# Six extra one-row products among the first 24 projection products of TensorE

**Profiler page.** The page is one execution under the profiler, slowest core; times in us unless marked ns, Lnnn a source line. Parts: engine busy times, 40 slices in busy tenths (PEclk is TensorE's granted clock), DMA queues, the critical chain, the costliest instruction groups (busy, mean ns, idle before and its releaser), DMA issues.

```text
span 821.9 us, 6911 instructions; the slowest of 8 cores (816.7 to 821.9 us)
## 1 busy us (share of the span) xinstructions
PE 687.2 (84%) x2968; PEld 307.9 (37%) x2968; DVE 214.9 (26%) x309; ACT 112.7 (14%) x172; POOL 55.1 (7%) x58
## 2 busy tenths in 40 slices
PE   7999999999988999899965697696676687686777
PEld 6777335666733334453321222222222222222222
DVE  3676846986671021210010000000000000000002
ACT  5233213360102311010010100000000000000002
POOL 2622040120000000010000000000000000000000
PEclk9999999999999999999989887878989887988889
DMA  8999999997999999999999999999999999999995
GB/s 275 326 340 341 344 338 338 346 335 236 317 345 338 345 335 342 346 345 329 354 347 338 339 344 344 340 345 342 343 340 340 344 343 339 346 342 343 343 335 185
DMA packets 25690, 273.26 MB, mean 332 GB/s; under 512 B 3191, under 2 KB 3240, under 8 KB 5308
## 3 DMA queue, kind: packets, MB, share of 16 engines
q1 hardware_dynamic: 24288, 267.82, 95.7%
q0 software_dynamic: 1088, 4.79, 1.9%
q10 hardware_dynamic: 284, 0.21, 0.1%
HBM read 272.55 MB, written 0.26 MB: 332 GB/s over the span
## 4 chain that ended last, share of the span: by engine, by line
DMA 38%; PE 30%; DVE 1%; issue 0%; ACT 0%
DMA quad<-weight_quads 34%; PE ps L559 14%; PE ps L548 11%; DMA slot<-weights 4%; PE ps L919 2%; PE ps L959 1%; PE ps L1009 1%; PE ps L781 1%; PE ps L771 1%; DVE xs L1621 0%; DVE qk_t L1662 0%; PE ps L978 0%; PE ps L731 0%; PE ps L758 0%; PE ps L739 0%
## 5 line engine op out<-in xcount | busy, mean ns | idle before, releaser
L559 PE MATMUL ps<-quad,xf_t 128*64 128x512 f32 x704 | 185.0, 680 | 72.6 <-DMA quad<-weight_quads 72.6
L559 PEld LDWEIGHTS ps<-quad,xf_t 128*64 128x64 f32 x704 | 56.7, 155 | 192.5 <-issue 149.4
L548 PE MATMUL ps<-quad,h_ff 128*64 128x512 f32 x288 | 81.2, 727 | 38.8 <-DMA quad<-weight_quads 38.8
L601 PE MATMUL ps<-x_tok,slot 128*128 128x256 f32 x496 | 110.3, 381 | 0.0
L601 PEld LDWEIGHTS ps<-x_tok,slot 128*128 128x128 f32 x496 | 93.5, 190 | 19.1 <-issue 7.0
L1717 DVE TENSOR_TENSOR ffn_product<-ps,par 128x384 f32<-128x384 f32 x11 | 6.1, 558 | 225.1 <-PE ps L1009 225.1
L548 PEld LDWEIGHTS ps<-quad,h_ff 128*64 128x64 f32 x288 | 27.0, 167 | 93.0 <-issue 93.0
L1274 ACT ACTIVATE gate_val<-ps,rstd_masked 128x512 f32<-128x512 f32 x11 | 7.6, 689 | 359.4 <-PE ps L559 359.4
L1728 DVE TENSOR_TENSOR h_ff<-ps,gate_silu 128x128 f32<-128x128 f32 x11 | 3.2, 294 | 141.3 <-ACT gate_silu L1280 141.3
L548 PE MATMUL ps<-slot,y_t 128*64 128x512 f32 x128 | 30.5, 619 | 0.4 <-DVE y_t L1498 0.4
L548 PE MATMUL ps<-slot,xg_t 128*64 128x512 f32 x128 | 29.2, 598 | 0.0
(11 more groups left out here) (221 smaller groups left out, 573.9 us busy)
## 6 DMA issues: line engine op xcount, KB each, us to landing
slot<-weights SPq DMA_DIRECT2D x126, 1024.0 KB, 19.6
quad<-weight_quads SPq DMA_DIRECT2D x31, 4096.0 KB, 27.9
mem_sb<-mem_n POOLq DMA_DIRECT2D x1, 2048.0 KB, 15.1
slot<-weights SPq DMA_DIRECT2D x3, 512.0 KB, 36.5
x_tok<-x_rest_t SPq DMA_DIRECT2D x1, 1536.0 KB, 15.4
skip_sb<-skip POOLq DMA_DIRECT2D x4, 256.0 KB, 8.2
w_filt_sb<-w_filt POOLq DMA_DIRECT2D x3, 256.0 KB, 12.2
x_tok<-x_first_t SPq DMA_DIRECT2D x1, 512.0 KB, 9.8
```

Of the source, the lines that this page charges most:

```text
L548: mm = pe.matmul(ps[rows(g), banks + b, :], stationary, w[:, c:c + HALF], start=start, stop=stop)
L559: mm = pe.matmul(ps[rows(g), bank, :], stationaries(k, g), w[:, c:c + HALF], start=start and k == 0, stop=stop and k == 1)
L601: mm = pe.matmul(ps[:, bank + t // 2, (t % 2) * S:(t % 2 + 1) * S], w[:, c:c + P], xg_all[:, 4 * q + k, :], start=(q == 0 and k == 0 and t ...
```

**Old kernel.**

| what | value |
|---|---|
| time, median of 2 | 823.15 us (822.5 to 823.8) |
| profiled execution, its time | 823.74 us |
| profiled execution, its span | 821.9 us |
| spans of the 8 cores | 816.7 to 821.9 us |
| PE busy | 687.2 us (84%) |
| DVE, ACT, POOL busy | 26%, 14%, 7% |
| DMA moved | 273.26 MB, mean 332 GB/s |
| mean granted TensorE clock of the slowest core | 0.928 |

**Computes.**

```python
h = rms_norm(x, g_mix); p = h @ w_in          # (256, 2048) @ (2048, 5120)
y_conf = conformer_conv_group(p[..., :2048])  # GLU, depthwise conv of 31 taps, LayerNorm, swish
k2 = hyena_filters(...)                       # features -> sin-MLP of three layers -> decay -> normalised
y_hyena = hyena_group(p[..., 2048:], ...)     # short conv, then twice: gate * FFT convolution with k2
x = x + concat([y_conf, y_hyena]) @ w_out
x = x + cross_attention(rms_norm(x), rms_norm(mem), w_q, w_k, w_v, w_o)
x = x + conv_glu_ffn(rms_norm(x), w_ffn_up, ..., w_ffn_down)
return rms_norm(x, g_final)
```

**Modification.** A product of one row (`ones[0:1, :]` on both sides, 128 columns out) is put ahead of the products number 4, 8, 12, 16, 20 and 24 of `project`, counted from 0. It writes the first 128 columns of bank 7 of PSUM, starting and ending its own sum; bank 7 is written afresh by `filter_taps(0)` before anyone reads it. Ahead of the first product TensorE also waits for the three memsets of GpSimd that set the constants, `ones` among them.

```diff
@@ -580,6 +581,12 @@
+            count = [0]
+
+            def quiet_product():
+
+                pe.matmul(ps[:, 7, 0:P], ones[0:1, :], ones[0:1, :], start=True, stop=True)
+
             def project(e, q):
 
                 bank = PROJ_BANK[e]
@@ -597,6 +604,9 @@
                 def multiply_piece(w, k_first, k_last, k_from=0):
                     for t in range(4):
                         for k in range(k_first, k_last):
+                            if count[0] % 4 == 0 and 0 < count[0] <= 24:
+                                quiet_product()
+                            count[0] += 1
                             c = (k - k_from) * HALF + t * P
                             mm = pe.matmul(ps[:, bank + t // 2, (t % 2) * S:(t % 2 + 1) * S], w[:, c:c + P],
                                            xg_all[:, 4 * q + k, :], start=(q == 0 and k == 0 and t % 2 == 0),
@@ -605,6 +615,7 @@
 
                 if e == 0 and q == 0:
 
+                    pe.wait_ge(constants_set, 3)
                     pe.wait_ge(first_landed, 16)
                     pe.wait_ge(gained, 1)
                     multiply_piece(first_sb[:, GAIN_COLS + S:], 0, 1)
```

**Forecast.** It took gapless TensorE early and the weight DMA from 407 us as bounds. Six products add 1.3 us without the switch, 2.4 us with it; 1.7 us was taken: 823.15 + 1.7 = 824.8 us, range 822.4 to 827.0 us.

**Outcome.** The kernel now needs 0.53% more time.

With the six added products the kernel takes 828.18 us against 823.35 us before, a ratio of 1.0053 (1.0036 to 1.0070): 0.53% or 4.4 us slower, within 2%, but above the range of 822.4 to 827.0 us. Some executions are slow because the cores of one die or of both show a lower granted clock, on one chip of the experiments nearly all; the ratio is that of the fast ones alone, so it gives 4.4 us where the two medians lie 4.8 us apart. The profiled execution took 827.08 us with a span of 825.1 us on its slowest core, now core 2 (the cores lie between 821.0 and 825.1 us).

A forecast was written before the change was run, and what follows sets the result against it.

The forecast's parts named there:

- within 2%: Whole kernel: time within 2% of before, chance 0.96; faster by over 2% 0.01, slower by over 2% 0.03.
- the place where the delay would arrive: At about 200 us, where DMA share falls to 0.57, the weight stream stands still longer by most of TensorE's delay.
- The cost of one added product: On TensorE among the projection products: 0.22 us by columns plus 0.17 us if the height switch costs, 0.39 us.
- Partly swallowed by the backlog: Early weight stream's backlog takes the delay at first; most of it stays, 1.7 us likeliest; if later backlog swallows it, nothing.
- The slow start: Rival at TensorE's first products: one-row products keep it slow over some 50 products, 16 us more, about 841 us; chance 0.03.

**Why the prediction was wrong: two terms too small.**

The kernel became 4.4 us slower (0.53%), with 1.7 us forecast. The direction, "within 2%", and the place where the delay would arrive were right; the size of the delay and the share of it that reaches the end were not.

**The main cause.** Each one-row product makes TensorE change from a stationary of 128 rows to a shorter one and back. That costs time on both sides, 0.60 us for a product whose columns are worth 0.22; the delay stands on an engine that has no gap; and the weight stream, which sets the end, is later by all of it. With the six products made 128 rows high, in the same places, TensorE was 0.70 us late instead of 3.65 us, and the kernel took 1.0014 (1.0000 to 1.0029) of the time before, 1.2 us instead of 4.4. So the height of the products, not their being there, makes about 3 of the 4.4 us (by the two intervals, between 1 and 5).

**The cost of one added product: sized at 0.39 us, measured 0.60 us.** The forecast took 0.22 us for the columns and 0.17 us for the switch, read from the small MLP's product (64 rows) between two projection groups, which held TensorE for 0.62 us. The trace after confirms what stands between the start of an added product and the next, 0.41 us. The forecast missed what the neighbours lose: four products between two added ones take 1.92 us, and 1.73 us between products of their own height. The trace before had this too: its 16 products ahead of the MLP's take 7.10 us (15.69 to 22.79), not 4 x 1.73 = 6.92, so the MLP's switch costs 0.37 us (0.19 in its own 0.62, 0.18 in the 7.10) and not 0.17. Six one-row products put behind the slow start made TensorE 3.37 us late, and 64 rows instead of one gave the same 0.41 us with the same 0.33 us of idle weight load ahead. A slip is in the sum as well: with the one added product that stands within the first eight priced at 0.39 us by its columns, as the forecast says, six make 1.5 us without the switch, not 1.3. The Trainium skill, "TensorEngine Tiling (Array Packing)", section "Key Properties", says that a change of the tiling mode drains TensorE. If a lower stationary counts as another mode, which no run here shows by itself, a loss on both sides is what that rule leads to, and the trace agrees: 0.09 us in the last record ahead, 0.10 us in the first behind.

**Partly swallowed by the backlog: wrong.** The forecast took 1.7 us, less than its own 2.4 us of delay, as only "most of the delay" was to stay. Six one-row products put later, behind the slow start, delayed TensorE by 3.37 us and the kernel by 4.4 us; twelve there, by 7.13 us and 8.8 us (ratio 1.0106, 1.0090 to 1.0121). The backlog of loads hides the delay only for a time. With the change the DMA share fell between 164 and 226 us from a mean of 0.90 to 0.86, and up to 410 us a core had loaded 1.27 MB less than before, 3.7 us at 342 GB/s. That isn't made up, as from about 410 us on the stream sets the end.

**The slow start: named as a rival at 841 us, and it happened in part.** TensorE starts at half its later rate: eight records take 3.75 us and later 1.99 us, although the granted clock reads 1.00. Before, this ended 4.0 to 6.1 us after the first projection product. With the change it lasted 8.9 to 13.4 us on 8 of 16 cores in two executions; those cores were 5.85 us late at the first product of the fourth group of sixteen, behind all that was added (32.91 us after the first one, against 27.06 before), the other eight 2.49 us. With twelve one-row products, one ahead of every second product from the start, it lasted 36.9 to 39.9 us on all 8 cores and the kernel took 23.3 us more; the same twelve behind the slow start cost 8.8 us. So one-row products do hold the slow rate. Six with 64 or 128 rows didn't, in one execution each. In the time of the change itself this part isn't seen: six one-row products behind the slow start, where no core was held, cost the same 4.4 us (both ratios 1.0053, 1.0036 to 1.0070). In the one execution that was traced before and after, the spans of the three held cores grew by 5.0 us and those of the other five by 2.0, which suggests that the hold does reach the end of a held core. Its share of the 4.4 us, between 0 and some 2 us, stays open. The Trainium skill, "TensorE: Matmul & The Clock Gate", section "What's actually happening", has the array start throttled, at 1.2 GHz, and go to 2.4 GHz by its own activity; the ratio of the two rates here, 0.427 us and 0.216 us from record to record, agrees.

**What to carry to other kernels.**

A tiny product is not cheap if its stationary has another height than its neighbours': here 128 columns cost 0.60 us with one row and 0.22 us with all 128. The price shows on both sides: what the neighbours lose has to be added to what the product itself takes. Where TensorE has no gap ahead of a stage in which a stream waits for it, a microsecond at the start of the program is a microsecond at the end, though 150 us of full DMA queues lie between. Many one-row products belong behind TensorE's slow start (twelve cost 8.8 us there and 23.3 us within it), and a slow start is read from the spacing of the records of every core, not from the slowest core's clock column.

**What the hardware showed that was not expected.**

- The slow rate was held, not merely prolonged by a little: with a one-row product ahead of every second full one, TensorE ran 24 full products at 1.0 us each for 34 us without turning fast, on all 8 cores, and turned fast within eight full products once they ended. An engine that was already fast was not slowed by the same pattern.
- With one ahead of every fourth, the same code turned fast after 4.1 us on some cores and after 13.4 us on others, in one execution. The times of arrival fall into groups, 4.1 to 4.7, 8.9 to 9.2 and 13.3 to 13.4 us, about as far apart as the added products are at the slow rate (4.4 us). What decides between them wasn't tried.
- 64 rows cost as much as one row in the switch (0.41 us), but held none of 8 cores at the slow rate.
